# RMS norm by token columns, a PSUM row for the scale, two-pass gate logits, and respaced steps in a hybrid decoder layer

### What does this kernel compute?

```python
h = x * rsqrt(mean(x * x, -1) + EPS) * norm_g
p = h @ w_in                      # 16*512 branch columns, 8 mLSTM gate logits, 4*1024 merge gates
i_pre, f_pre = m_i + ml_gate_b[:4], m_f + ml_gate_b[4:]       # the 8 logits
# A: gated conv of width 3; B: retention, 4 heads; C: conv of width 31, layer norm, swish; D: mLSTM, 4 heads
branches = stack([o_a, o_r, o_c, o_m])                        # each 512 wide
y = sum_n(sigmoid(g_n) * (o_n @ w_br[n])) @ w_out
out = rmsnorm(x + y, final_g)                                 # and the recurrent states
```

### What does the change do?

The squares of x are added up over the eight feature slices in SBUF: block 0 on VectorE, blocks 1 and 2 on GpSimd (`total_of`). Four matmuls per block with tokens as output rows (88 each) finish the sum as four columns (`square_sums`). Root and reciprocal run on those 88 x 4 columns. Four matmuls against the identity spread them back into a row of 352 in PSUM (`spread_row`), and VectorE scales all eight slices with that row; GpSimd no longer scales. `h_hi` and `h_lo` are made in three parts of 3, 3 and 2 slices. The logits' weight tile holds its high part in columns 0 to 7 and its low part in columns 32 to 39, so that two passes replace three, and `m1` adds both with a selection matrix (`sel`). The weights of units 0 and 1 are loaded ahead of x's third piece, and unit 1 is split first. VectorE's constants are set before the norm instead of behind it. The later steps of the heads in the last phases, the weight combinations and the layer norm stand at other places of the plan.

```diff
+PARTS = (slice(0, 3), slice(3, 6), slice(6, 8))
+CK = BLK // 4
+IFC, IFW = 8, 40
...
-        tasks.update(spread(steps[6:], 12, 1.3))
+        for x, step in zip((12, 13, 14, 15, 17, 18, 19, 22, 23), steps[6:]):
+            tasks.setdefault(x, []).extend(step)
         if h:
-            for i in range(6):
-                tasks.setdefault(12 + i, []).append(("comb", h - 1, i))
+            for i, x in enumerate((3, 7, 11, 13, 16, 19)):
+                tasks.setdefault(x, []).append(("comb", h - 1, i))
             for c in range(3):
-                tasks.setdefault(18 + 2 * c, []).append(("comb_split", h - 1, c))
+                tasks.setdefault((20, 22, 23)[c], []).append(("comb_split", h - 1, c))
         phase(late(ret(h), z(h + 3)), tasks)
 
-    tasks = spread(attention(7), 0, 1.4)
+    tasks = {}
+    for x, step in zip((0, 1, 2, 4, 5, 6, 8, 9, 11, 13, 15, 17, 18, 20, 21), attention(7)):
...
-        for late_by, step in ((0, "ln0"), (3, "lnm"), (4, "ln1"), (7, "ln1b"), (10, "lnv"), (11, "lns"), (13, "ln2")):
-            tasks_at(at + 14 * b + late_by, (step, b))
+        for late_by, step in ((0, "ln0"), (5, "lnm"), (6, "ln1"), (9, "ln1b"), (12, "lnv"), (13, "lns"), (15, "ln2")):
+            tasks_at(at + 16 * b + late_by, (step, b))
     for g in range(4):
-        tasks_at(at + 42 + 5 * g, ("ln3a", g))
-        tasks_at(at + 44 + 5 * g, ("ln3", g))
-    assert at + 44 + 15 <= 14 * 23 + 8, at
+        tasks_at(at + 48 + 4 * g, ("ln3a", g))
+        tasks_at(at + 50 + 4 * g, ("ln3", g))
+    assert at + 50 + 12 <= 14 * 23 + 8, at
...
+    emit_split(("plain", 1))
     emit_split(("plain", 0))
-    emit_split(("plain", 1))
...
-        rstd_b = at("rstd_b", [P, T], F32, acc_at + 8 * KD * BLK)
+        rcol = at("rcol", [CK, 12], F32, acc_at + 8 * KD * BLK)
...
+        if_tile = w_hi[0][:, 0:KD * IFW].rearrange("p (k c) -> p k c", c=IFW)
+        rows = [pb[:, 0:BLK], bank[5][:, 0:BLK], tb[:, 512 - BLK:512]]
...
-            def mean(b):
+            def square_sums(b):
+
+                pe.wait_ge(total, b + 1)
+                for j in range(4):
+                    mm = pe.matmul(tb[0:CK, 4 * b + j:4 * b + j + 1], sq[b % 2][:, 0, CK * j:CK * j + CK], ones[:, 0:1],
+                                   start=True, stop=True)
+                mm.then_inc(ss_done, 1)
+
+            def spread_row(b):
 
                 if b == 0:
-
-                    for i in range(2):
-                        keep_busy((12, 5)[i])
-                        pe.wait_ge(half_sum, i + 1)
-                        mm = pe.matmul(tb[:, 0:BLK], ones[:, :], sq[0][:, 4 * i, :], start=(i == 0), stop=(i == 1))
-                    mm.then_inc(ss_done, 1)
-                    return
-                for k in range(KD):
-                    if k % 4 == 0:
-                        pe.wait_ge(sq_done, 2 * b + k // 4 + 1)
-                    mm = pe.matmul((pb if b == 1 else bank[5])[:, 0:BLK], ones[:, :],
-                                   sq[b % 2][:, k, :], start=(k == 0), stop=(k == KD - 1))
-                mm.then_inc(ss_done, 1)
+                    pe.wait_ge(ident_in, 16)
+                pe.wait_ge(recip_done, b + 1)
+                for j in range(4):
+                    mm = pe.matmul(rows[b][:, CK * j:CK * j + CK], rcol[:, 4 * b + j:4 * b + j + 1].to_broadcast([CK, P]),
+                                   ident[0:CK, 0:CK], start=True, stop=True)
+                mm.then_inc(row_ready, 1)
 
 
             pe.wait_ge(ones_set, 1)
-            mean(0)
-            keep_busy(12)
-            mean(1)
+            keep_busy(20)
+            square_sums(0)
+            keep_busy(3)
+            spread_row(0)
             keep_busy(14)
+            square_sums(1)
 
             last = {}
 
@@ -1060,22 +1076,34 @@
                 n = place(u, b)
                 if half:
                     blk_half(u, b, 1)
-                    if n == 0:
-                        mean(2)
+                    if n == 1:
+                        square_sums(2)
                     return
                 if b == 0:
 
                     pe.wait_ge(lo_done, AT_SPLIT[("plain", u)] + 1)
-                if u == 0:
-
-                    pe.wait_ge(hl_dve, b + 1)
-                    pe.wait_ge(hl_pool, b + 1)
                 take(n % BANKS)
                 e, c = FREED[("blk", u, b)]
                 last[n % BANKS] = (freed[e], c)
                 blk_half(u, b, 0)
+                if u == 0 and b < 2:
+                    spread_row(b + 1)
+
...
+            def if_half(b, half):
+
+                out = bank[place(0, b) % BANKS][0:IFW, 0:BLK]
+                for k in range(4 * half, 4 * half + 4):
+                    if k in (0, 3, 6):
+                        pe.wait_ge(hl_dve, 3 * b + k // 3 + 1)
+                    pe.matmul(out, if_tile[:, k, :], h_hi[:, k, tok(b)], start=(k == 0), stop=False)
+                    mm = pe.matmul(out, if_tile[:, k, :], h_lo[:, k, tok(b)], start=False, stop=(k == KD - 1))
+                if half:
+                    mm.then_inc(blk_done, 1)
...
-                    mm = pe.transpose(tb[0:r, 8 * c:8 * c + 8], gif[0:8, seg(c)], ident[0:8, 0:8])
+                    mm = pe.matmul(tb[0:r, 8 * c:8 * c + 8], gif[:, seg(c)], sel[:, :], start=True, stop=True)
...
-                act.activation(rstd_b[:, tok(b)], (tb, pb, bank[5])[b][:, 0:BLK], ACT.Sqrt, scale=0.5,
-                               bias=eps[:, :]).then_inc(sqrt_done, 1)
-
-            def upper(b):
-                for ready, ks in ((hn_pool, slice(0, KP)), (hn_dve, slice(KP, KD))):
-                    act.wait_ge(ready, b + 1)
-                    act.activation(h_hi[:, ks, tok(b)], xt[:, b, ks, :], ACT.Copy).then_inc(hh_done, 1)
-
-            def gain(b):
-
-                act.wait_ge(sq_done, 2 * b + 1)
-                for k in range(KP):
-                    mul = act.activation(xt[:, b, k, :], xt[:, b, k, :], ACT.Copy, scale=ng[:, k:k + 1])
-                mul.then_inc(hg_act, 1)
-
-            act.wait_ge(ones_set, 2)
+                act.activation(rcol[:, 4 * b:4 * b + 4], tb[0:CK, 4 * b:4 * b + 4], ACT.Sqrt, scale=0.5,
+                               bias=eps[0:CK, :]).then_inc(sqrt_done, 1)
+
+            def upper(b, i):
+                act.wait_ge(hn_dve, 3 * b + i + 1)
+                ks = PARTS[i]
+                act.activation(h_hi[:, ks, tok(b)], xt[:, b, ks, :], ACT.Copy).then_inc(hh_done, 1)
+
+            act.wait_ge(ones_set, 4)
...
-            gain(0)
             split(0)
             root(0)
             square(2)
             square(3)
-            gain(1)
-            upper(0)
+            split(1)
+            upper(0, 0)
+            upper(0, 1)
+            upper(0, 2)
+            square(4)
             root(1)
-            split(1)
-            square(4)
             square(5)
-            gain(2)
-            upper(1)
+            upper(1, 0)
+            upper(1, 1)
             root(2)
-            upper(2)
+            upper(1, 2)
+            for i in range(3):
+                upper(2, i)
...
+            def total_of(b):
+
+                q, n = sq[b % 2], 4 * (b - 1)
+                for i in range(2):
+                    h = q[:, 4 * i:4 * i + 4, :]
+                    pool.wait_ge(sq_done, 2 * b + i + 1)
+                    pool.tensor_tensor(h[:, 0:2, :], h[:, 0:2, :], h[:, 2:4, :], ALU.add).then_inc(pool_step, 1)
+                    pool.wait_ge(pool_step, n + 2 * i + 1)
+                    pool.tensor_tensor(h[:, 0, :], h[:, 0, :], h[:, 1, :], ALU.add).then_inc(pool_step, 1)
+                pool.wait_ge(pool_step, n + 4)
+                pool.tensor_tensor(q[:, 0, :], q[:, 0, :], q[:, 4, :], ALU.add).then_inc(total, 1)
+
+            split(0)
+            total_of(1)
+            split(1)
+            total_of(2)
...
-            def normal(b):
-                pool.wait_ge(hg_act, b + 1)
-                pool.wait_ge(recip_done, b + 1)
-                pool.tensor_tensor(xt[:, b, 0:KP, :], xt[:, b, 0:KP, :],
-                                   rstd_b[:, tok(b)].unsqueeze(1).to_broadcast([P, KP, BLK]), ALU.mult).then_inc(hn_pool, 1)
-
-            def lower(b):
-                pool.wait_ge(hh_done, 2 * b + 1)
-                pool.tensor_tensor(h_lo[:, 0:KP, tok(b)], xt[:, b, 0:KP, :], h_hi[:, 0:KP, tok(b)].bitcast(F32),
-                                   ALU.subtract).then_inc(hl_pool, 1)
-
-            split(0)
-            normal(0)
-            lower(0)
-            split(1)
-            for b in (1, 2):
-                normal(b)
-                lower(b)
...
+            def lower(b, i):
+                dve.wait_ge(hh_done, 3 * b + i + 1)
+                TT(h_lo[:, PARTS[i], tok(b)], xt[:, b, PARTS[i], :], h_hi[:, PARTS[i], tok(b)].bitcast(F32),
                    ALU.subtract).then_inc(hl_dve, 1)
 
-            def root(b):
+            def reciprocal(b):
                 dve.wait_ge(sqrt_done, b + 1)
```

(145 more changed lines are left out.)

### What did one profiled run look like?

One profiled execution on the slowest core, in us unless ns is written; L12 is line 12 of the kernel. 1 busy time (PEld: TensorE's weight loads), 2 busy tenths in 40 slices (PEclk: granted clock), 3 DMA queues, 4 the chain that ended last, 5 costly groups with the idle time before them and its releaser, 6 DMA issues.

```text
span 1533.1 us, 26819 instructions
## 1 busy us (share of the span) xinstructions
PE 1493.2 (97%) x10433; PEld 1453.1 (95%) x10433; DVE 899.8 (59%) x1748; ACT 494.9 (32%) x989; POOL 674.9 (44%) x489
## 2 busy tenths in 40 slices
PE   8899999999999999999999999999999999999998
PEld 7899999999999999899999999999889999999886
DVE  6552433456667564617877877877666424875532
ACT  5333322222323233233333333333444421220321
POOL 4321212121131232268677777676658754662100
PEclk9999999999999999999999999999999999999999
DMA  4121212121120221222222222232133466654321
GB/s 172 46 97 42 72 42 85 57 86 66 50 74 29 88 74 50 81 93 88 84 92 76 75 84 81 84 99 84 51 106 106 147 215 202 216 176 142 115 83 72
DMA packets 64133, 144.92 MB, mean 95 GB/s; under 512 B 7672, under 2 KB 36360, under 8 KB 63880
## 3 DMA queue, kind: packets, MB, share of 16 engines
q1 hardware_dynamic: 56616, 116.62, 23.5%
q0 software_dynamic: 6192, 22.27, 4.0%
q10 hardware_dynamic: 1200, 4.33, 0.7%
HBM read 107.55 MB, written 35.64 MB: 93 GB/s over the span
## 4 chain that ended last, share of the span: by engine, by line
PE 87%; DVE 9%; ACT 2%; issue 1%; POOL 1%; DMA 1%; DVEq 0%; ACTq 0%; SPq 0%; POOLq 0%
PE bank L1135 11%; PE bank L1133 11%; PE bank L1134 11%; PE bank L1084 9%; PE bank L1086 9%; PE bank L1085 9%; PE bank L1151 4%; PE bank L1152 4%; PE bank L1153 4%; PE bank L1340 2%; PE bank L1342 2%; PE bank L1341 2%; DVE xt L1880 1%; DVE rt L2421 1%; PE sums_ps L1238 1%
## 5 line engine op out<-in xcount | busy, mean ns | idle before, releaser
L1084 PE MATMUL bank<-h_hi,w_hi 128*128 128x352 f32 x1032 | 344.8, 334 | 8.9 <-DVE h_lo L1859 5.5
L1086 PE MATMUL bank<-h_hi,w_lo 128*128 128x352 f32 x1032 | 333.2, 323 | 0.0
L1085 PE MATMUL bank<-h_lo,w_hi 128*128 128x352 f32 x1032 | 332.7, 322 | 0.0
L1715 POOL TENSOR_TENSOR w_lo<-stage,w_hi 128x1024 fp32r<-128x1024 f32 x45 | 108.1, 2403 | 380.9 <-ACT w_hi L1382 380.9
L1715 POOL TENSOR_TENSOR t_lo<-stage,t_hi 128x512 fp32r<-128x512 f32 x140 | 186.4, 1335 | 138.1 <-ACT t_hi L1382 138.1
L1133 PE MATMUL bank<-h_hi,t_hi 128*128 128x264 f32 x864 | 247.1, 286 | 0.0
L1134 PE MATMUL bank<-h_lo,t_hi 128*128 128x264 f32 x864 | 245.9, 285 | 0.0
L1135 PE MATMUL bank<-h_hi,t_lo 128*128 128x264 f32 x864 | 245.4, 284 | 0.0
L1084 PEld LDWEIGHTS bank<-h_hi,w_hi 128*128 128x128 f32 x1032 | 195.2, 189 | 10.6 <-DVE h_lo L1859 6.1
L1085 PEld LDWEIGHTS bank<-h_lo,w_hi 128*128 128x128 f32 x1032 | 195.8, 190 | 0.1
L1086 PEld LDWEIGHTS bank<-h_hi,w_lo 128*128 128x128 f32 x1032 | 194.8, 189 | 0.0
(11 more groups left out here) (340 smaller groups left out, 2857.8 us busy)
## 6 DMA issues: line engine op xcount, KB each, us to landing
stage<-in_wa SPq DMA_DIRECT2D x64, 512.0 KB, 3.3
piece<-g_rows SPq DMA_DIRECT2D x96, 176.0 KB, 2.8
stage<-in_wg SPq DMA_DIRECT2D x32, 512.0 KB, 3.8
g_rows<-sgt SPq DMA_DIRECT2D x112, 132.0 KB, 1.8
o_raw<-o_rows SPq DMA_DIRECT2D x16, 528.0 KB, 6.6
stage<-in_wb SPq DMA_DIRECT2D x32, 256.0 KB, 2.8
xr<-in_xtok SPq DMA_DIRECT2D x9, 512.0 KB, 3.5
xt<-in_xT SPq DMA_DIRECT2D x6, 704.0 KB, 8.6
```

The lines of the kernel that those rows point to most:

```text
L1084: pe.matmul(out, hi, h_hi[:, k, tok(b)], start=(k == 0), stop=False)
L1085: pe.matmul(out, hi, h_lo[:, k, tok(b)], start=False, stop=False)
L1086: mm = pe.matmul(out, lo, h_hi[:, k, tok(b)], start=False, stop=(k == KD - 1))
L1715: pool.tensor_tensor(lo, split_src(item), hi.bitcast(F32), ALU.subtract).then_inc(lo_done, 1)
```

### How fast was the old version?

| what | value |
| --- | --- |
| time, median of 3 (lowest, highest) | 1533.76 us (1532.49, 1539.73) |
| the profiled execution: its time, its span | 1534.89 us, 1533.1 us |
| TensorE (PE) busy | 1493.2 us, 97% |
| VectorE (DVE), GpSimd (POOL), ScalarE (ACT) busy | 899.8, 674.9, 494.9 us |
| chain that ended last, share of the span | PE 87%, DVE 9%, ACT 2% |
| TensorE busy in 0 to 50 us (with its filler matmuls) | 39.2 us of 50 |
| TensorE busy in 500 to 700 us | 189.6 us of 200 |
| convolution multiply-add on VectorE, 1024 columns, one input in PSUM | 116 of them, 1285 ns each |

### What was predicted before the run?

TensorE was taken to bound the kernel nearly everywhere (97% busy), VectorE at the start. Terms of 14 + 4 + 4 = 22 us off 1533.8 gave 1512 us, 8 times in 10 between 1504 and 1522.

### What happened to the run time?

The edit saved 1.2% of the run time.

The changed kernel takes 1516.52 us (median of 4, 1511.69 to 1517.60), the kernel before 1534.24 us (median of 4): 17.7 us less, ratio 0.9881, 95% interval [0.9862, 0.9899]. The profiled execution is the fastest of the four, 1511.69 us with a span of 1509.8 us, so its trace is 23.3 us shorter than that of before; over 5 us of this the median does not have. The granted TensorE clock (the share of full speed at which TensorE was let run) over a whole execution was 0.995 in the fastest of the four and 0.990 to 0.993 in the others.

The account below looks back on a forecast made before the run.

Parts of the forecast that it names:

- 14 us for the start: Start of the kernel: last h_lo lands 11 us earlier, and the last block's logit matmuls save another 3 us.
- The multiplications would no longer stall beside GpSimd: VectorE's scaling in the start: with the row from PSUM, no stalls expected; eight slices at 0.585 us take 4.7 us.
- Blocks every 8.5 us, last h_lo at 40 us: VectorE's chain in the start: 8.5 us a block against 13.0, first multiplication about 13.5, last h_lo 11 us earlier.
- 1 to 2 us of disturbance: VectorE's subtractions in the start: 1 to 2 us of stalls expected beside GpSimd's new additions.
- Weights earlier, which I expect to cost nothing: Loads in the start: the weights' loads move ahead of the later pieces of x, at no expected cost.
- The logits' last block and third pass, 3 us: Gate logits in the start: last block's matmuls follow the three h_lo parts and lose their third pass, saving 3 us.
- Spacing, 4 + 4 us: Later TensorE waits: 4 us off the 8.7 before the last heads' transposes, 4 off the layer norm sums' 6.1.
- The prediction's way to the other side: Respaced steps collide with VectorE's evictions, GpSimd's additions stall multiplications; time stays near 1535 us; within 0.5% given 0.05.

### Why was the prediction right, and where its terms were off?

**Faster by 22 us, 1512 in a range of 1504 to 1522: right.** Measured were 1516.5 against 1534.2 us. The main cause is twofold, and both halves were run alone. The new plan positions alone took 10.9 us off the kernel before (1522.8 us), the new start alone 6.9 us (1526.7 us), and 17.7 us were measured for both. In the start it is VectorE's chain that became shorter: its reciprocals take 0.17 instead of 2.35 us, its multiplications 4.02 us for eight slices instead of 6.9 us for five, and the last h_lo lands at 42.2 instead of 50.85 us. The spacing took away TensorE's waits of 8.7 and 6.1 us and a stretch of reduced clock around the last head. The prediction had the halves the wrong way round in size: 14 us for the start, 8 us for the spacing. So its sum lies 4 us from the measured gain because a term 7 us too large and one 3 us too small partly cancel, and that is luck. How the start's 6.9 us divide between the short reciprocals, the row in PSUM and the shorter logits was not measured.

**The multiplications would no longer stall beside GpSimd: right, and the cause of it is shown.** Eight multiplications that take the scale row from PSUM took 4.02 us per block (0.50 us from one to the next, where the sum had the single duration, 0.585), five from SBUF had taken 6.9 us. With the same row copied to SBUF the eight took 7.35 and 6.53 us beside GpSimd's additions and 4.06 us with GpSimd idle. The Trainium skill, "SBUF — State Buffer", section "SBUF: two separate sides", says that a VectorE instruction with two SBUF inputs and a GpSimd instruction that reads SBUF lock each other out for a whole instruction; this trace agrees, with a longest multiplication of 2.8 us beside a GpSimd instruction of 2.8 us, and with a VectorE add of 352 columns that took 2.54 instead of 0.52 us beside GpSimd's split of a weight tile.

**Blocks every 8.5 us, last h_lo at 40 us: the step that failed.** Block 2 did follow block 1 after 8.0 us, but block 1 followed block 0 after 11.3 us, and the first multiplication began at 15.8, not 13.5 us. The prediction priced VectorE's own instructions and took GpSimd's new additions for 1 to 2 us of disturbance. They are the chain itself: block 1's five additions ran from 14.7 to 21.95 us, and only then came its sum, root, reciprocal and row. The root waited for TensorE, the reciprocal for VectorE's subtractions, and the row (four products against the identity) stood behind eight logit matmuls and took 1.8 us at TensorE's half clock, where it takes 1.0 us at full clock. Even in the fastest execution the last h_lo landed at 42.2 us. With the same start and the old plan positions the last of these additions, which takes 0.95 us when left alone, took 4.03 us beside VectorE's subtractions, and the first step behind the norm came at 48.0 instead of 45.1 us; with a third pass in the logits it took 4.06 us. In both traces it began within 0.06 us of those subtractions. The wait that had been VectorE's is now GpSimd's; that the order in which the two arrive decides on it is read from traces, no run forced it.

**"Weights earlier, which I expect to cost nothing": missed, by 2 us.** The other unit's weights now come ahead of the small logit tile, and GpSimd's split of them (9.50 to 11.85 us) falls on VectorE's third add, which took 2.54 us; where the full-width logit tile was loaded again and the split began at 10.72 us, the same add took 0.53 us and the first multiplication began at 13.9 us, against 15.6 us with the small tile and the same fillers (0.6 us of this is an earlier landing of x). Block 1 loses it as well, since ScalarE squares block 1 only behind block 0's root.

**TensorE's clock was not in the sum.** With 20 filler matmuls (their results are not used, they only keep TensorE busy) ahead of the first sums TensorE stood idle for 3.8 us from 8.5 us on. Its mean granted clock was then 0.70 from 12 to 16 us, 0.50, which is 1.2 of 2.4 GHz, from 16 to 20 us, and again 0.59 from 24 to 28 us. With 34 fillers ahead of the first sums and 28 instead of 14 ahead of the second it stayed at 1.00 to the end of the start, and the kernel took 1512.1 us in the median, 4.4 us less, with runs 2.7 us apart instead of 5.9. Over whole executions the granted clock was 0.995 to 0.997 with these fillers and 0.990 to 0.995 without. But the ranges of the times overlap (1511.15 to 1513.80 and 1511.69 to 1517.60 us) and the step that ends the start came at 44.9 instead of 45.1 us in the two traces, so it is likely, and not shown, that the 4.4 us are the clock's. The Trainium skill, "TensorE: Matmul & The Clock Gate", section "What's actually happening", has these two levels, and activity as what releases the throttle; the trace agrees, as the clock fell behind the idle stretch and stayed up where it was filled.

**The logits' last block and third pass, 3 us: too small in the start, and part of it comes back behind it.** From the last h_lo to the step that joins the two halves of the logits it takes 2.9 us instead of 7.4 us, 4.5 us less. Before, TensorE stood idle for 5.2 us ahead of that block and took its first nine matmuls 0.29 us apart instead of 0.16 us; now it goes through it while VectorE still makes the parts. A third pass put back cost 2.5 to 3.1 us of the start. The joining step itself takes 2.1 instead of 0.7 us (eighteen matmuls for nine transposes), and the clock falls to 0.60 in the four microseconds behind it, where it was 1.00 before; from this step to the first head's transposes it takes 113.3 instead of 110.5 us. This 2.8 us was missed. With full clock in the gaps, the logits as they were before cost 4.3 us (1516.4 against 1512.1 us), but part of that is GpSimd's longer split of the full-width tile, 2.99 instead of 0.96 us, for which TensorE waited 2.2 us.

**Spacing, 4 + 4 us: too little by 3 us.** The waits before the transposes went from 8.7 to 1.4 us and a further wait of 2.8 us to 0.9 us, and the clock, 0.86 and 0.79 for 20 us around the last head, stayed at 1.00. So the window products began 9.1 us earlier with the spacing alone, where the prediction had 4 us. The layer norm gave 1.0 us with the spacing alone and 2.7 us in the full change instead of 4, though its wait went from 6.1 to 0.4 us: 3.1 us and 1 to 2 us reappeared before window products behind VectorE. The prediction's way to the other side, a collision of the respaced steps with VectorE's other work, so did happen: with 2.2 us more in the heads' steps it cost some 6.7 us of new waits, less than half of what the spacing took away.

### What carries over to other kernels?

Where VectorE and GpSimd both work from SBUF, put one large operand of VectorE's critical instruction into PSUM, and then look at what the same meeting does to the other engine: its work is part of a chain as soon as a sum of the next block hangs on it. When a phase at the start is shortened, its filler matmuls must be counted anew, since filling the gaps of the shortened start gave another 4.4 us in the median. Test the parts of a change alone; here two parts that looked 14 and 8 us large were 7 and 11.

### What was not expected of the hardware?

The VectorE multiplication of 352 columns costs 0.5 us with its scale row in either memory. Beside GpSimd it still costs 0.5 us with the row in PSUM, yet 0.8 to 0.9 us on average with the row in SBUF. A GpSimd add of 352 columns took 0.95, 1.82 or 4.03 us, by how VectorE's three subtractions stood to it. TensorE's clock fell not only behind idle time but also behind a stretch of 2 us of thin matmuls (8 columns) in which it shows no idle time: 0.60 from 48 to 52 us, with the eighteen matmuls that join the logits' halves at 45.1 to 47.2 us. In the kernel before, with nine transposes at this place, it stayed at 1.00, and so it did where they were put back. There the logit matmuls ahead of them had their full 128 columns of weights again instead of 40, so which of the two matters is open.
